# Layer 0 of an RG-LRU backbone: three of five convolution taps as fp32 products on TensorE, the sum and gate one chunk later, the last scan in two parts

### What is the reference?

```python
def rglru_direction(xc, w_a, b_a, w_x, b_x, lam, h0, reverse):
    r  = sigmoid(blockdiag(xc, w_a) + b_a)
    ig = sigmoid(blockdiag(xc, w_x) + b_x)
    log_a = (-LRU_C * r) * softplus(-lam)
    a = exp(log_a)
    u = sqrt(-expm1(2.0 * log_a)) * (ig * xc)
    ...                                   # reverse in time for the backward direction
    h, h_last = linear_recurrence(a, u, h0)

def lru_mixer(x, w_in, conv_w, conv_b, ..., w_out, h0):
    gate, rec = split(x @ w_in, 2)
    xc = depthwise_conv(rec, conv_w, LRU_PAD_L, LRU_PAD_R) + conv_b
    h_f, s_f = rglru_direction(xc, ..., reverse=False)
    h_b, s_b = rglru_direction(xc, ..., reverse=True)
    y = gelu(gate) * (h_f + h_b)
    return y @ w_out, [s_f, s_b]

x = layer_norm(ALPHA * x + g1 * out)
x = layer_norm(ALPHA * x + g2 * squared_relu_mlp(h))
```

### Which lines change?

Only layer 0's pass (`q == 0`) and the output projections of both RG-LRU layers are changed. From chunk 1 on, taps 1, 2 and 3 are fp32 products of TensorE with diagonal matrices (three 128x128 scalings of an identity on VectorE for each chunk), which VectorE adds from PSUM to taps 0 and 4. The bf16 copy moves from ScalarE to VectorE. The sum of both directions and the product with gelu are done an iteration later, after taps 0 and 4 of the next chunk. On TensorE and ScalarE, `rec` of chunk `c + 2` is taken ahead of the gates of `c + 1`. The last chunk's backward scan is done in two halves, each with its own sum and product. Four output units of the first half are begun with seven of their eight products, in all four PSUM pairs, and the layer norm's sums follow later. Some tiles of the modulation weights are loaded and reduced at other places.

```diff
...
+    IDENT = b16(small(64), P)
+    PE_TAPS = (1, 2, 3)
+    DIAG = [[f32(REST + (3 * i + k) * 512, P) for k in range(3)] for i in range(2)]
...
-    WMB_AT = [0, 1, 2, 3, 3, 2, 2, 3, 2, 3, 2, 3]
+    WMB_AT = [0, 1, 2, 3, 3, 2, 2, 2, 3, 2, 3, 2]
...
+        def four_ahead(l, h, g):
+
+            ps = []
+            for mo in range(4):
+                p = pair()
+                claim(p, (z, (2 * l, h, mo)))
+                bank['out', l, h, mo] = p
+                ps.append(p)
+                for k in range(7):
+                    e.wait_ge(*yrec.at((l, k, h)))
+                    for b in (slice(0, 512), slice(512, 1024)):
+                        e.matmul(PS[p][:, b], lhsT=w8(g, mo)[k], rhs=y_of(l, k, h)[:, b], start=(k == 0), stop=False)
+            e.wait_ge(*yrec.at((l, 7, h)))
+            for mo in range(4):
+                for b in (slice(0, 512), slice(512, 1024)):
+                    ins = e.matmul(PS[ps[mo]][:, b], lhsT=w8(g, mo)[7], rhs=y_of(l, 7, h)[:, b], start=False, stop=True)
+                ins.then_inc(*mm.up(('out', l, h, mo)))
+
...
+                ahead = kinds[l] == 0 and h == HALVES[l][0]
+                if ahead:
+                    four_ahead(l, h, gs[0])
+                for mo in range(4 if ahead else 0, C):
...
-                    flush()
-                    pending.append((ln, h, mo))
+                    if ahead and mo < 6:
+                        stats(ln, h, 2 * mo - 8)
+                        stats(ln, h, 2 * mo - 7)
+                    elif ahead and mo == 6:
+                        stats(ln, h, 4)
+                        stats(ln, h, 5)
+                    else:
+                        flush()
+                    if not ahead or mo >= 6:
+                        pending.append((ln, h, mo))
...
+
+        def conv_taps(c):
+
+            rp3 = segs(PASS[0].RP, 260)
+            e.wait_ge(*diag.at(c))
+            e.wait_ge(*edge.at((0, c)))
+            for hh in range(2):
+                p = pair()
+                claim(p, (conv, (0, c, 'p', hh)))
+                bank['cv', c, hh] = p
+                for b in range(2):
+                    out = segs(PS[p][:, b * 512:b * 512 + 512], 256)
+                    s0 = hh * 4 + b * 2
+                    for i, k in enumerate(PE_TAPS):
+                        ins = e.matmul(out, lhsT=DIAG[c % 2][i], rhs=rp3[:, s0:s0 + 2, k:k + 256], start=(i == 0),
+                                       stop=(i == len(PE_TAPS) - 1))
+                ins.then_inc(*mm.up(('cv', c, hh)))
 
         def lru_both(q, gb):
             gr = take('k8', 'lru_w_in')
@@ -673,7 +730,15 @@
                 blocks(q, 0, RING[slot[gb]])
                 recs(q, 1, w8(gr, 1))
             last = len(PASS[q].halves) - 1
+            if q == 0:
+                conv_taps(1)
             for c in range(C):
+                if q == 0 and c + 2 < C:
+                    if c + 2 == 4:
+                        gr = take('k8', 'lru_w_in')
+                    recs(q, c + 2, w8(gr, (c + 2) % 4))
+                    if c + 2 == 3:
+                        give(gr, ('rec', q, 3, last))
                 if c + 1 < C:
                     if c + 1 == 4:
                         gg = take('k8', 'lru_w_in')
...
-                if c + 2 < C:
+                if q == 0 and c + 2 < C:
+                    conv_taps(c + 2)
+                if q != 0 and c + 2 < C:
                     if c + 2 == 4:
                         gr = take('k8', 'lru_w_in')
...
-                e.wait_ge(*conv.at((q, c - 1, 4)))
+                e.wait_ge(*conv.at((q, c - 1, 'p', 1) if q == 0 and c > 1 else (q, c - 1, 4)))
...
-            conv_copy(q, c)
+            if q != 0:
+                conv_copy(q, c)
             gate_tanh(q, c)
...
+                if q == 0 and c + 2 < C:
+                    rec_out(q, c + 2)
                 if c + 1 < C:
                     lru_front(q, c + 1)
-                if c + 2 < C:
+                if q != 0 and c + 2 < C:
                     rec_out(q, c + 2)
...
-                        for n in (24 + 2 * mo, 25 + 2 * mo):
-                            four_tile(n)
+                        if mo in (3, 5, 7):
+                            early_mods(7 + (mo - 3) // 2)
...
-                    e.wait_ge(*conv.at((q, c, k - 1)))
+                    e.wait_ge(*conv.at((q, c, 0 if k == 4 and q == 0 and c else k - 1)))
                     e.scalar_tensor_tensor(out=xc3, in0=rp3[:, :, k:k + 256], scalar=w, in1=xc3, op0=ALU.mult,
                                            op1=ALU.add).then_inc(*conv.up((q, c, k)))
 
-        def conv_a(q, c):
+        def conv_edges(q, c):
             p = PASS[q]
             rp3, n = segs(p.RP, 260), p.n
+            if q == 0 and c:
+                if c == 1:
+                    e.wait_ge(*id_in.at(0))
+                if c >= 3:
+                    e.wait_ge(*mm.at(('cv', c - 2, 1)))
+                for i, k in enumerate(PE_TAPS):
+                    ins = e.tensor_scalar(out=DIAG[c % 2][i], in0=IDENT, scalar1=V('lru_cw', k * 8 + c), scalar2=None,
+                                          op0=ALU.mult)
+                ins.then_inc(*diag.up(c))
             for hh in range(len(p.halves)):
                 e.wait_ge(*rec.at((q, c, hh)))
             if q == 2:
...
                             op0=ALU.mult).then_inc(*edge.up((q, c)))
+
+        def conv_a(q, c):
+            if q != 0:
+                conv_edges(q, c)
             e.wait_ge(*edge.at((q, c)))
-            taps(q, c, (0, 1, 2))
+            taps(q, c, (0, 4) if q == 0 and c else (0, 1, 2))
 
         def conv_b(q, c):
-            taps(q, c, (3, 4))
+            if q != 0 or c == 0:
+                taps(q, c, (3, 4))
+            if q != 0:
+                return
+            p = PASS[0]
+            e.wait_ge(*conv.at((0, c, 4)))
+            if c == 0:
+                e.tensor_copy(out=p.XCB, in_=p.XC).then_inc(*xcv.up(c))
+                return
+            for hh in range(2):
+                xc = p.XC[:, half(hh)]
+                e.wait_ge(*mm.at(('cv', c, hh)))
+                e.tensor_tensor(out=xc, in0=PS[bank['cv', c, hh]], in1=xc, op=ALU.add).then_inc(*conv.up((0, c, 'p', hh)))
+            e.wait_ge(*mm.at(('bd', 0, 2, c - 1, 1)))
+            e.wait_ge(*conv.at((0, c, 'p', 1)))
+            e.tensor_copy(out=p.XCB, in_=p.XC).then_inc(*xcv.up(c))
 
...
+        def last_scans(c, between):
+
+            p = PASS[0]
+            (UF, UB), (AF_, AB) = p.U[c % 2], p.A[c % 2]
+            early_mods(6)
...
+            for h in (1, 0):
+                u, a = UB[:, half(h)], AB[:, half(h)]
+                Yh = y_of(0, c, h)
+                e.tensor_tensor(out=u, in0=u, in1=p.SQ[1][:, half(h)], op=ALU.mult).then_inc(*uin.up((0, c, 1, 1, h)))
+                e.wait_ge(*uin.at((0, c, 1, 1, h)))
+                e.tensor_tensor_scan(out=u[:, ::-1], data0=a[:, ::-1], data1=u[:, ::-1], initial=first, op0=ALU.mult,
+                                     op1=ALU.add).then_inc(*scan.up((0, 1, c, h)))
+                e.wait_ge(*scan.at((0, 1, c, h)))
+                first = UB[:, HT:HT + 1]
+                if h == 0:
+                    e.wait_ge(*ready.at((0, 0, c)))
+                e.tensor_copy(out=STB[:, 32 + 4 * c:36 + 4 * c], in_=UB[:, 0:HT:256]).then_inc(*ready.up((0, 1, c)))
+                e.tensor_tensor(out=UF[:, half(h)], in0=UF[:, half(h)], in1=u, op=ALU.add).then_inc(*yrec.up((0, c, 's', h)))
+                e.wait_ge(*yrec.at((0, c, 's', h)))
+                e.wait_ge(*gelu.at((0, c, 1)))
+                e.tensor_tensor(out=Yh, in0=Yh, in1=UF[:, half(h)], op=ALU.mult).then_inc(*yrec.up((0, c, h)))
+                if h:
+                    between()
...
+        def states_out(q, c):
+
+            p, l = PASS[q], PASS[q].l
+            UF, UB = p.U[c % 2]
+            Yc = b16(HID_LO + c * 2 * p.W, p.W)
+            e.tensor_tensor(out=UF, in0=UF, in1=UB, op=ALU.add).then_inc(*yrec.up((l, c, 's')))
+            e.wait_ge(*yrec.at((l, c, 's')))
+            e.wait_ge(*gelu.at((q, c, len(p.halves) - 1)))
+            e.tensor_tensor(out=Yc, in0=Yc, in1=UF, op=ALU.mult).then_inc(*yrec.up((l, c, 0)))
+            yrec.same((l, c, 1), (l, c, 0))
+
+        def lru_first(between):
+
+            for c in range(C):
+                if c + 1 < C:
+                    conv_a(0, c + 1)
+                    between()
+                if c:
+                    states_out(0, c - 1)
+                if c + 1 < C:
+                    conv_b(0, c + 1)
+                    between()
+                if c == C - 1:
+                    last_scans(c, between)
+                    return
+                scans(0, c, between, (0,))
+                if c + 2 < C:
+                    conv_edges(0, c + 2)
+                scans(0, c, between, (1,))
+                drive(0, c + 1)
 
         def lru(q, between=lambda: None):
...
-                lru(0, lambda: next(late, None))
```

(73 more changed lines are left out.)

### What did one profiled run look like?

The page is one execution under the profiler, slowest core; times in us unless marked ns, Lnnn a source line. Parts: engine busy times, 40 slices in busy tenths (PEclk is TensorE's granted clock), DMA queues, the critical chain, the costliest instruction groups (busy, mean ns, idle before and its releaser), DMA issues.

```text
span 2804.3 us, 28387 instructions; the slowest of 8 cores (2781.4 to 2804.3 us)
## 1 busy us (share of the span) xinstructions
PE 2248.6 (80%) x10092; PEld 986.4 (35%) x10092; DVE 1689.7 (60%) x2049; ACT 1298.9 (46%) x1184; POOL 81.7 (3%) x152
## 2 busy tenths in 40 slices
PE   0555529999999999999999956988899934457995
PEld 0122214444444444444444422433344411123442
DVE  5699977634642576563466656857766668744124
ACT  1688866350322432553044236412655558855302
POOL 0000000000000000000000000000000000000000
PEclk9877769999999999999999978999999977778997
DMA  9520076666654232165665321556574311022441
GB/s 275 197 38 1 15 187 168 134 150 150 157 137 76 45 69 52 35 153 131 151 165 127 69 43 40 130 147 132 134 151 81 67 30 30 19 44 51 79 79 63
DMA packets 60778, 280.26 MB, mean 100 GB/s; under 512 B 13792, under 2 KB 13920, under 8 KB 39904
## 3 DMA queue, kind: packets, MB, share of 16 engines
q0 software_dynamic: 28480, 147.37, 29.6%
q1 hardware_dynamic: 32160, 131.09, 13.8%
HBM read 413.14 MB, written 12.65 MB: 152 GB/s over the span
## 4 chain that ended last, share of the span: by engine, by line
PE 58%; ACT 11%; DVE 10%; issue 10%; DMA 8%; SPq 2%; DVEq 0%; ACTq 0%; POOLq 0%
PE ps L517 57%; DMA arena<-wmodT 6%; ACT arena L800 2%; DVE arena L1231 2%; DVE arena L1115 1%; DMA arena<-xT 1%; PE ps L529 1%; ACT arena L812 1%; DVE arena L1198 1%; DVE arena L1367 1%; ACT arena L980 1%; SPq L1805 1%; ACT arena L994 1%; ACT arena L997 1%; DVE arena L1237 1%
## 5 line engine op out<-in xcount | busy, mean ns | idle before, releaser
L517 PE MATMUL ps<-arena 128*128 128x512 bf16 x9760 | 2192.1, 386 | 489.3 <-ACT arena L954 229.1
L517 PEld LDWEIGHTS ps<-arena 128*128 128x128 bf16 x9760 | 960.3, 99 | 1712.9 <-issue 615.4
L846 ACT ACTIVATE arena<-ps,arena 128x1024 bf16<-128x1024 f32 x224 | 247.5, 1110 | 307.9 <-PE ps L517 266.2
L1115 DVE SCALAR_TENSOR_TENSOR arena<-arena 128x1024 f32<-128x1024 f32 x192 | 232.5, 1220 | 238.1 <-DMA arena<-wmodT 238.1
L768 ACT ACTIVATE arena<-arena 128x1024 bf16<-128x1024 f32 x112 | 117.4, 1049 | 525.3 <-DVE arena L1198 525.3
L1198 DVE SCALAR_TENSOR_TENSOR arena<-ps,arena 128x1024 f32<-128x1024 f32 x112 | 143.5, 1282 | 328.5 <-PE ps L517 327.9
L1270 DVE TENSOR_TENSOR arena<-arena 128x1024 bf16<-128x1024 bf16 x224 | 152.8, 689 | 245.2 <-ACT arena L846 244.6
L1367 DVE SCALAR_TENSOR_TENSOR arena<-arena 128x1024 f32<-128x1024 f32 (+1 forms) x96 | 157.4, 1640 | 10.3
L767 ACT ACTIVATE arena<-arena 128x1024 bf16<-128x1024 f32 x56 | 59.0, 1054 | 188.8 <-DVE arena L1198 188.8
L800 ACT ACTIVATE arena<-arena 128x1024 bf16<-128x1024 f32 x88 | 103.9, 1231 | 91.7 <-DVE arena L1237 91.7
L1798 POOL DMA_DIRECT2D arena<-wstream x136 | 72.1, 531 | 2513.5 <-PE ps L517 2480.6
(11 more groups left out here) (149 smaller groups left out, 1037.3 us busy)
## 6 DMA issues: line engine op xcount, KB each, us to landing
arena<-wstream POOLq DMA_DIRECT2D x136, 1024.0 KB, 9.2
arena<-wmodT SPq DMA_DIRECT2D x148, 512.0 KB, 5.4
arena<-wmodT SPq DMA_DIRECT2D x11, 2048.0 KB, 19.3
arena<-xT SPq DMA_DIRECT2D x8, 1024.0 KB, 28.2
xsp<-arena SPq DMA_DIRECT2D x8, 1024.0 KB, 27.3
arena<-xsp SPq DMA_DIRECT2D x8, 1024.0 KB, 11.8
yT<-arena SPq DMA_DIRECT2D x8, 512.0 KB, 3.2
arena<-wgates POOLq DMA_DIRECT2D x2, 1024.0 KB, 12.2
```

The lines of the kernel that those rows point to most:

```text
L517: ins = e.matmul(PS[p][:, b], lhsT=ws[i], rhs=xs[i][:, b], start=(i == 0), stop=(i == n - 1))
L846: e.activation(out=HID[j], in_=PS[bank['up', l, h, j]], func=AF.Relu, bias=V('b1', l * 32 + j)).then_inc(*relu.up((l, h, j)))
L1115: e.scalar_tensor_tensor(out=wm, in0=wm, scalar=1.0, in1=SB, op0=ALU.mult, op1=ALU.mult, accum_out=MODL[l][:, n:n + 1]).then_inc(*modp.up( ...
```

### How long did it take before?

| what | us |
|---|---|
| median of 3 runs (lowest to highest) | 2802.12 (2801.76 to 2860.41) |
| profiled execution, own time | 2805.88 |
| its span on the slowest core | 2804.3 |
| spans of the 8 cores | 2781.4 to 2804.3 |
| 250 to 300 us (within layer 0): PE, DVE, ACT busy of 50 | 28.32, 46.32, 44.14 |
| same stretch: granted TensorE clock, of full speed | 0.75 |
| whole span: PE, DVE, ACT busy | 2248.6, 1689.7, 1298.9 |
| one VectorE operation 128x1024 that reads PSUM (`L1198`) | 1.282 |
| last chunk: VectorE begins the product before its first scan at | 391.29 |

### What did the forecast say?

The prediction saw no full engine in layer 0's chunk, bounded by handing over between engines, with TensorE pacing the projections at both ends. Savings of 24 (chunks) + 8 (layer 3) + 6 (layer 0) = 38 us gave 2764 us, range 2742 to 2788.

### Faster or slower?

Change in run time: -1.4%.

| | before | changed |
|---|---|---|
| undisturbed runs, times in us | 2801.76, 2802.12 | 2756.11, 2770.11 |
| profiled execution, us | 2805.88 | 2770.11 |
| spans of the 8 cores, us | 2781.4 to 2804.3 | 2738.7 to 2768.6 |

The ratio is 0.9857, 95% interval 0.9823 to 0.9892: faster by 1.4%, about 40 us, which is within 2% of before. (The medians of all four runs, 2811.07 and 2963.41, also hold disturbed executions, in the changed kernel two in which one die ran at a granted clock of 0.79; the ratio leaves them out.)

What follows compares the result with a forecast made beforehand.

Steps and rivals of the forecast that it cites:

- the main term: Layer 0's chunk loop: lighter VectorE and ScalarE save 3.4 us per chunk, seven times, 24 of the 38 us forecast.
- 34 us per chunk, 3.4 saved, seven times, 24 us: Layer 0's loop: a chunk falls from 37.4 to 34 us, with VectorE at 32.0, ScalarE at 31.1 and some waiting left.
- the waits that the forecast named: Layer 0, before the change: ScalarE waits 27.2 us for rec products and 5.0 for taps, placed in the 250 to 300 us stretch.
- Room for twelve fp32 products of up to 1.3 us: TensorE in layer 0: 37.4 - 21.2 us per chunk is free for the twelve products, which no row prices.
- the feared course: Layer 0: slow fp32 products and held PSUM pairs make TensorE lead at 43 us per chunk, 2827 us; slower by over 2%: 0.03.
- Layer 3's end, 8 us: Output projections after layer 3's last y: products done ahead in idle time save 8 us, of 12 us for 56 products.
- Layer 0's tail, 6 us: Layer 0's output projections: products done ahead save 6 us, less for PSUM emptying, the second half scan and modulation tile waits.

Runs made afterwards that it cites:

- run 2770: The profiled run of the changed kernel, with the whole change against the kernel before: 2770.11 us, where the other undisturbed run took 2756.11.

### Why was the prediction right?

The forecast was 2764 us (2742 to 2788), within 2% of before; the changed kernel took 2756.11 and 2770.11 us. The total is right, and so are the mechanism and the direction of each term, but the main term was set too small and something that was not forecast took part of it back.

Main cause of the outcome: in layer 0, three of five convolution taps left VectorE for TensorE, which had stood idle there, and a chunk, one of the eight steps of layer 0's loop, fell from 37.39 to 31.85 us. With all taps put back on VectorE and the rest of the change kept, a chunk took 36.36 us, so the taps are 4.5 of the 5.5 us, and layer 0's norm began 24.1 us later, of 39.3 us gained there. That is shown, and so is that they need the other two parts of the change. With rec taken late as before, but with the products, a chunk took 34.24 us; with the bf16 copy back on ScalarE, 33.9 us. The parts overlap: taken out one by one they cost 4.5, 2.4 and 2.05 us, 8.95 together, while all of them brought 5.54. The rows bear out why: two engines had to be relieved at once. A whole chunk before, of 37.4 us, held 34.0 us of VectorE's work, and 32.8 of ScalarE's with some 4.5 us of waiting for TensorE's products.

Point by point:

- "34 us per chunk, 3.4 saved, seven times, 24 us": measured 31.85, and 34.9 us up to the last chunk's scan; five of the seven distances fell by 5.5 us, the first and the last by about 3. The 34 were VectorE's work, put at 32.0, and two more us for waiting. VectorE was busy 30.9 us and stood still 0.9 (core 3, one whole chunk), so each of the two was about 1 us too large. Part of the first is that the work was scaled from a stretch of 50 us, which gave 34.6 us per chunk before where a whole chunk has 34.0. ScalarE's, put at 31.1, came to 30.8. In the same way the waits that the forecast named, 27.2 us for rec and 5.0 for the taps, are those of all chunks, from 90 to 400 us, and not of that stretch.
- "Room for twelve fp32 products of up to 1.3 us": 24 matmul records, two for each product, took 10.55 us, 0.88 us each, four times the 0.22 of a bf16 product. The Trainium skill, "FP8 and Floating Point Precision", section "TensorE Precision Notes", has four passes for true fp32; the trace agrees. TensorE went from 19.8 to 28.8 us busy per chunk (core 3, one whole chunk), not to 19.8 + 10.5, because its granted clock rose from 0.77 to 1.00, the 2.4 GHz level, once the 17 us pause of each chunk was gone: before, the first 14 products behind the pause took 5.15 us at a granted clock of 0.61 (core 7, 215.71 to 220.86 us), and at 0.22 us each they take 3.1. So the feared course, in which products of 1.4 us each make TensorE the pace and the time 2827 us, did not come, though only 3 us per chunk were left.
- Layer 3's end, 8 us: measured 9.9. Layer 0's tail, 6 us: 4.5 from the last chunk's scan to the norm. Both come from the units begun ahead: without them layer 3's norm was 9.9 us later again, and layer 0's came 7.9 us later, so the other edits of that tail, the scan in two parts and the modulation tiles in new places, cost about 3 us of it; which of them was not tried.
- Not forecast: these terms make 49 us, and cores 2 to 7 ended 46.9 us earlier on average. In one of the two runs cores 0 and 1 had a granted clock of 0.77 and 0.81 from 380 to 520 us, where core 4 had 0.94 and 1.00, and ended last, at 2768.6 and 2758.2 us; the others ended by 2752.0. That made the run 2770 instead of 2756 us. So the forecast 38 us match the average of both runs partly by luck: a term too small by 11 us against a loss of clock that was not in the sum.

### What carries over to other kernels?

Where no engine is full in a stage, look at which idle engine could take operations from the two fullest, and price the operation there at the clock that the engine will have when its pause is gone. Moving work pays fully only if the order is changed with it, so that what the new engine needs is made a step earlier; half the move (products without the early rec) gave 3.2 of 5.5 us. A chain of waits that runs through one engine says which one sets the pace, but not how close the next one is: ScalarE had about 1 us of 31.85 to spare, and 1.9 us given back to it lengthened the chunk by 2.05.

### What did the runs show of the hardware?

- One fp32 product of 128x128 by 128x512 stands as two matmul records and takes 0.88 us at a granted clock of 1.00. The records' own mean, 594 ns, isn't the pace: 24 of them took 10.55 us.
- In the profiled run of the changed kernel two of eight cores, 0 and 1 of one die, ran at a granted clock of 0.81 from 460 to 520 us with PE 99% busy, while the other six had 0.99 or 1.00: 16 products took 4.20 instead of 3.45 us. With the copy on ScalarE it was cores 4 and 5 (0.81), again two of a die; in two more runs of that kernel one pair, 4 and 5 or 0 and 1, had a mean granted clock of 0.923 to 0.928 and the other six cores 0.934 to 0.937. In the profiles of the kernel before and of the other three experiments no core was below 1.00 from 460 to 520 us. 0.81 is neither of the two levels, 1.2 and 2.4 GHz (0.50 and 1.00). The Trainium skill, "TensorE: Matmul & The Clock Gate", Part 1, tells of a current limiter that takes the whole die to 13/16, 0.81; the size agrees, but here two cores of the die were spared. What set it off was not tried.
